# State-space share of the output projection moved into the block solve, GpSimd in the state-space tiles, attention maxima two units ahead

### Which function is being tuned?

```python
# state-space scan, per direction, chunks of 128 tokens; X is x * dt
y_diag = einsum('bclhn,bcshn,bhcls,bcshp->bclhp', C, B, exp(segsum(A)), X)
y_off = einsum('bclhn,bchpn,bhcl->bclhp', C, states, exp(A_cs))
y = y_forward + y_backward + D * xh
y_ssd = rmsnorm(y * silu(z))
# RWKV-7: S = S * w - (S kk) kka + v k, per token; y = S r; both directions
# differential attention: 4 heads, two softmax maps of 32 dimensions
x = x + g1 * (concatenate([y_ssd, y_rwkv, y_att]) @ w_out)
```

### Which lines change?

- State-space tiles: VectorE multiplied the decays by dt, added both directions, and multiplied by the inner products; it also multiplied C into the off-diagonal factors. Now GpSimd multiplies x by dt (two operations of 128x384 per tile) and C into the factors (four of 64x384); VectorE multiplies the inner products into each direction's decays (four of 128x384), and TensorE sums the directions with six more products per tile. VectorE's reading of the finished tile comes ahead of the next tile's products.
- Attention: scores and maxima run two units ahead, in halves around the transposes of the weights; the modulation products of that stretch move with them.
- Output projection: chunks 0 to 2 (24 products of 384 columns per layer) get jobs of their own, `po0` to `po7`: two ahead of the transposes of step 0, six behind its masks' products. VectorE adds each to the residual, two ahead of the block solve and six behind it. The masks of step 0 move from there into the step.
- RWKV step 0: the 24 products with the zero state are left out.

The order of the bank jobs and ScalarE's side of the attention follow; they are not shown.

```diff
...
-        diff = ar_a[:, 0:1536].rearrange("p (u t) -> p u t", u=12)
+        diff2 = [ar_a[:, at:at + 1536].rearrange("p (u t) -> p u t", u=12) for at in (0, 4608)]
         ecs2 = [ar_a[:, at:at + 1536].rearrange("p (u t) -> p u t", u=12) for at in (1536, 3072)]
-        gmat2 = [ar_a[:, at:at + 768].rearrange("p (u t) -> p u t", u=6) for at in (4608, 5376)]
+        xdt2 = [a[:, 0:768].rearrange("p (d n) -> p d n", d=2) for a in (vtok.rearrange("p t n -> p (t n)"), stg)]
...
+                for t in range(TT):
+                    if t == 0:
+                        g.wait_ge(S["dt_one"], 1)
+                        g.wait_ge(S["conv_done"], 5)
+                    if t > 1:
+                        g.wait_ge(S["bank_full"], table[f"yb{t - 2}"].n + 1)
+                    g.wait_ge(S["emptied_a"], table[f"xtr{t}"].count)
+                    for d in range(2):
+                        xs = tok[:, t, 0:384].rearrange("p (h v) -> p h v", h=6)
+                        steps = dts[:, t, 6 * d:6 * d + 6].unsqueeze(2).to_broadcast([P, 6, 64])
+                        g.tensor_tensor(xdt2[t % 2][:, d].rearrange("p (h v) -> p h v", h=6), xs, steps, ALU.mult).then_inc(S["xdt_ready"], 1)
+                        g.wait_ge(S["xdt_ready"], 2 * t + d + 1)
+                    g.wait_ge(S["emptied_a"], table[f"csr{t}2"].count)
+                    for gg in range(2):
+                        r = slice(64 * gg, 64 * gg + 64)
+                        for d in range(2):
+                            u = slice(6 * d + 3 * gg, 6 * d + 3 * gg + 3)
+                            cb_ = conv[r, 4, TOF[t]:TOF[t] + P].unsqueeze(1).to_broadcast([64, 3, P])
+                            g.tensor_tensor(ecs2[t % 2][r, u, :], ecs2[t % 2][r, u, :], cb_, ALU.mult).then_inc(S["cd_ready"], 1)
+                            g.wait_ge(S["cd_ready"], 4 * t + 2 * gg + d + 1)
...
+                    pe.wait_ge(S["g_ready"], 2 * t + 2)
+                    pe.wait_ge(S["xdt_ready"], 2 * t + 2)
                     if t == 0:
                         pe.wait_ge(S["s_ready"], 2)
                     yb = [claim(f"y{'ab'[gg]}{t}") for gg in range(2)]
                     out = [yb[h // 3][64 * (h % 2):64 * (h % 2) + 64, P * (h // 2):P * (h // 2) + P] for h in range(6)]
-                    for h in range(6):
-                        mm(out[h], tok[:, t, 64 * h:64 * h + 64], gmat2[t % 2][:, h, :], h not in (2, 5), False)
+                    for d in range(2):
+                        if d == 1:
+                            pe.wait_ge(S["emptied_v"], table[f"cb{t}1"].count)
+                        for h in range(6):
+                            mm(out[h], xdt2[t % 2][:, d, 64 * h:64 * h + 64], diff2[t % 2][:, 6 * d + h, :], d == 0 and h not in (2, 5), False)
+                    pe.wait_ge(S["cd_ready"], 4 * t + 4)
...
-                        scores((u + 1) // 2, (u + 1) % 2)
+                    if u + 2 < 2 * TT:
+                        scores(u + 2, (0, 1))
                     if u in (0, 2):
-                        q = 8 + u // 2
-                        full(ada_turn(q - 1, claim(f"at{q - 1}"), 0))
-                        arb = claim(f"ar{q}")
-                        ada_half(q, 0, arb, True)
-                    if u in (1, 3):
-                        ada_half(8 + u // 2, 1, arb)
+                        ada(8 + u // 2)
...
+                    weight_turns(u // 2, u % 2)
+                    if u + 2 < 2 * TT:
+                        scores(u + 2, (2, 3))
                     weighted_values(u // 2, u % 2)
                 low_rank("w", 1)
...
+                def scan_part(lo, hi):
+                    for m in range(lo, hi):
+                        b = claim(f"po{m}")
+                        for c in range(NJ):
+                            i = mm(b[:, 0:NT], slot2(OUT_SLOT + c // 2)[:, c % 2, P * m:P * m + P], yv[:, c, :], c == 0, c == NJ - 1)
+                        full(i)
+                for q in range(2):
+                    arrived(OUT_SLOT + q)
+                scan_part(0, 2)
                 for s in range(3):
...
+                    if s == 0:
+                        scan_part(2, KD)
...
-                    for d in range(2):
+                    for d in range(2 if s > 0 else 0):
...
-                    for d in range(2):
+                    for d in range(2 if s > 0 else 0):
...
-                outs, first, second = [], (0, 1, 2, 6, 7), (3, 4, 5)
+                outs, first, second = [], (6, 7), (3, 4, 5)
...
-                    ecs, gmat = ecs2[t % 2], gmat2[t % 2]
-                    v.wait_ge(S["emptied_a"], table[f"csr{t}2"].count)
-                    for gg in range(2):
-                        r = slice(64 * gg, 64 * gg + 64)
-                        for d in range(2):
-                            u = slice(6 * d + 3 * gg, 6 * d + 3 * gg + 3)
-                            cb_ = conv[r, 4, TOF[t]:TOF[t] + P].unsqueeze(1).to_broadcast([64, 3, P])
-                            go(TTT(ecs[r, u, :], ecs[r, u, :], cb_, ALU.mult), "cd_ready")
-                    v.wait_ge(S["e_ready"], 2 * t + 2)
                     for d in range(2):
-                        dv = diff[:, 6 * d:6 * d + 6, :]
-                        (go, do)[d](TTT(dv, dv, bc3(dts[:, t, 6 * d:6 * d + 6], 6, P), ALU.mult), "v_chain")
-                    do(TTT(gmat[:, :, :], diff[:, 0:6, :], diff[:, 6:12, :], ALU.add))
-                    for gg in range(2):
-                        b = filled(f"cb{t}{gg}")
-                        gv = gmat[:, 3 * gg:3 * gg + 3, :]
-                        go(TTT(gv, b[:, 0:P].unsqueeze(1).to_broadcast([P, 3, P]), gv, ALU.mult), "emptied_v")
-                    v.wait_ge(S["emptied_v"], table[f"cb{t}1"].count)
-                    v.wait_ge(S["cd_ready"], 4 * t + 4)
-                    tell("g_ready")
+                        v.wait_ge(S["e_ready"], 2 * t + d + 1)
+                        for gg in range(2):
+                            b = filled(f"cb{t}{gg}")
+                            gv = diff2[t % 2][:, 6 * d + 3 * gg:6 * d + 3 * gg + 3, :]
+                            go(TTT(gv, b[:, 0:P].unsqueeze(1).to_broadcast([P, 3, P]), gv, ALU.mult), "g_ready" if d == 0 else "emptied_v")
...
+                    if t + 1 < TT:
+                        decay_out(t + 1)
...
-                score_max(0)
+                score_max(0, range(4))
+                score_max(1, range(4))
...
+                    if u + 2 < 2 * TT:
+                        score_max(u + 2, (0, 1))
                     if u in (0, 2):
...
+                    if u + 2 < 2 * TT:
+                        score_max(u + 2, (2, 3))
...
+                def gated_out(name, m):
+                    b = filled(name)
+                    for n, (st, lo, hi) in enumerate(seg):
+                        go(STT(out=x_t[:, m, lo:hi], in0=b[:, lo:hi], scalar=mod[:, G1 + m, st:st + 1], in1=x_t[:, m, lo:hi],
+                               op0=ALU.mult, op1=ALU.add), "emptied_v" if n == 1 else "v_chain")
+                gated_out("po0", 0)
+                gated_out("po1", 1)
                 solve_blocks()
-                for g4 in range(4):
-                    masked(0, "L2", m_l2, g4, "l2_masked")
-                for g4 in range(4):
-                    masked(0, "M2", m_m2, g4, "m2_masked")
-                for g4 in range(4):
-                    masked(0, "M1", m_m1, g4, "m1_masked")
+                for m in range(2, KD):
+                    gated_out(f"po{m}", m)
...
-                    for g4 in range(4 if s > 0 else 0):
+                    for g4 in range(4):
...
-                        if s > 0:
-                            masked(s, "M2", m_m2, g4, "m2_masked")
+                        masked(s, "M2", m_m2, g4, "m2_masked")
...
```

More of the change, by code:

```diff
@@ L181, in job_order @@
     for t in range(TT):
-        jobs += (csr(t + 1) + cb(t + 1) if t + 1 < TT else []) + ada(5 + t) + [(f"ya{t}", "v"), (f"yb{t}", "v")]
-    sc = lambda u: [(f"sc{u // 2}{u % 2}{i}", "a") for i in range(4)]
-    jobs += [("sfin0", "a"), ("sfin1", "a")] + sc(0) + [("sn", "a")]
+        more, late = (csr(t + 1), cb(t + 1)) if t + 1 < TT else ([], [])
+        y = [(f"ya{t}", "v"), (f"yb{t}", "v")]
+        jobs += more + (ada(5 + t) + y + late if view == "emptied" else late + ada(5 + t) + y)
+    sc = lambda u, h: [(f"sc{u // 2}{u % 2}{i}", "a") for i in (2 * h, 2 * h + 1)] if u < 2 * TT else []
+    pv = lambda u: [(f"pv{u // 2}{u % 2}", "v")] if u >= 0 else []
+    lora = lambda n, d: [(f"l{n}{d}{j}", "a") for j in range(NJ)]
+    ahead = 1 if view == "emptied" else 2
+    jobs += [("sfin0", "a"), ("sfin1", "a")] + [i for u in range(ahead) for h in range(2) for i in sc(u, h)] + [("sn", "a")]
     for u in range(2 * TT):
-        jobs += sc(u + 1) if u + 1 < 2 * TT else []
+        jobs += pv(u - 1) if view == "emptied" else []
+        jobs += sc(u + ahead, 0)
+        ar = []
         if u in (0, 2):
```

(76 more changed lines are left out.)

### Where does the old version spend its time?

One profiled execution on the slowest core, in us unless ns is written; L12 is line 12 of the kernel. 1 busy time (PEld: TensorE's weight loads), 2 busy tenths in 40 slices (PEclk: granted clock), 3 DMA queues, 4 the chain that ended last, 5 costly groups with the idle time before them and its releaser, 6 DMA issues.

```text
span 1594.2 us, 29266 instructions
## 1 busy us (share of the span) xinstructions
PE 1389.8 (87%) x11779; PEld 1238.1 (78%) x11779; DVE 790.5 (50%) x1643; ACT 461.8 (29%) x890; POOL 34.6 (2%) x41
## 2 busy tenths in 40 slices
PE   5899877479998899999969997664999979999997
PEld 3699654469964899999958995444998559999996
DVE  3552686755654535222455329677465462542223
ACT  1533445523302211111133343562332022111102
POOL 1000000000000100000000000000000001000000
PEclk9999887779999899999979999876999989999998
DMA  9833351311113289999463344422110135999951
GB/s 313 276 108 117 103 201 45 118 26 29 47 39 106 52 292 294 296 292 304 160 214 104 95 133 141 152 107 39 24 53 1 38 115 155 297 295 295 296 185 40
DMA packets 200053, 238.99 MB, mean 150 GB/s; under 512 B 36116, under 2 KB 160744, under 8 KB 199736
## 3 DMA queue, kind: packets, MB, share of 16 engines
q1 hardware_dynamic: 196736, 228.35, 44.8%
q0 software_dynamic: 1664, 7.63, 1.5%
q10 hardware_dynamic: 1512, 1.08, 0.3%
HBM read 232.96 MB, written 6.44 MB: 150 GB/s over the span
## 4 chain that ended last, share of the span: by engine, by line
PE 76%; DVE 12%; ACT 4%; issue 4%; DMA 4%; SPq 1%; ACTq 0%; POOLq 0%; DVEq 0%; POOL 0%
PE ps L719 60%; PE ps L723 5%; PE ps L725 4%; PE ps L724 4%; ACT ar_a L2055 2%; PE ps L731 2%; DMA ring<-in_w_in 1%; DMA ring<-in_ada_w 1%; DVE ar_a L1536 1%; DVE ar_a L1540 1%; DVE ar_a L1525 1%; DMA h_t<-inverse_blocks 1%; DVE ar_a L1519 1%; ACT ar_a_r L2055 1%; DVE y_t L1746 1%
## 5 line engine op out<-in xcount | busy, mean ns | idle before, releaser
L719 PE MATMUL ps<-h_t,ring 128*128 128x128 f32 x2688 | 310.1, 277 | 5.0 <-ACT h_t L2055 5.0
L719 PEld LDWEIGHTS ps<-h_t,ring 128*128 128x128 f32 x2688 | 306.6, 194 | 5.4 <-issue 5.4
L719 PE MATMUL ps<-y_t,ring 128*128 128x128 f32 (+1 forms) x1600 | 240.8, 309 | 0.3
L719 PEld LDWEIGHTS ps<-y_t,ring 128*128 128x128 f32 x1600 | 201.6, 192 | 34.7 <-issue 1.8
L2055 ACT ACTIVATE ar_a<-ps 128x384 f32<-128x384 f32 (+3 forms) x198 | 79.4, 457 | 467.3 <-PE ps L719 398.0
L1991 DVE TENSOR_TENSOR ar_a<-ps,ar_a 128x256 f32<-128x256 f32 x42 | 17.8, 424 | 247.3 <-ACT ar_a L2055 247.3
L719 PE MATMUL ps<-h_t,ar_a 128*128 128x128 f32 x720 | 92.3, 286 | 38.2 <-DVE h_t L1717 38.2
L725 PE MATMUL ps<-ar_a_r,ring_r 128*128 128x384 f32 x368 | 124.2, 338 | 0.0
L719 PEld LDWEIGHTS ps<-h_t,ar_a 128*128 128x128 f32 x720 | 88.4, 201 | 39.6 <-DVE h_t L1717 38.6
L723 PE MATMUL ps<-ar_a_r,y_t_r 128*128 128x384 f32 x280 | 95.1, 340 | 2.9 <-PE ps L725 2.5
L724 PE MATMUL ps<-ar_a_r,y_t_r 128*128 128x384 f32 x280 | 93.6, 334 | 0.0
(11 more groups left out here) (328 smaller groups left out, 2091.0 us busy)
## 6 DMA issues: line engine op xcount, KB each, us to landing
ring<-in_moe_w SPq DMA_DIRECT2D x126, 1024.0 KB, 5.6
ring<-in_ada_w SPq DMA_DIRECT2D x48, 1024.0 KB, 6.0
ring<-in_w_in SPq DMA_DIRECT2D x24, 1024.0 KB, 7.1
ring<-in_w_out SPq DMA_DIRECT2D x8, 1024.0 KB, 6.9
h_t<-inverse_blocks SPq DMA_DIRECT2D x12, 384.0 KB, 4.1
inverse_blocks<-zeros POOLq DMA_DIRECT2D x1, 2322.0 KB, 12.5
cst<-shape_constants POOLq DMA_DIRECT2D x1, 1539.0 KB, 7.0
out<-ar_a POOLq DMA_DIRECT2D x3, 512.0 KB, 2.9
```

Source lines behind the costliest of these rows:

```text
L719: return pe.matmul(out, lhsT, rhs, start=start, stop=stop)
```

### How fast was the old version?

| | |
|---|---|
| median of three runs | 1594.49 us (1593.38 to 1596.89) |
| profiled execution, its own time | 1595.86 us |
| span of its trace | 1594.2 us |
| TensorE busy (matmul) | 1389.8 us, 87% |
| VectorE busy | 790.5 us, 50% |
| ScalarE busy | 461.8 us, 29% |
| GpSimd busy | 34.6 us, 2% |
| mean granted TensorE clock | 0.933 |
| chain of waits, by engine | TensorE 76%, VectorE 12%, ScalarE 4% |

### What did the forecast say?

VectorE was taken to pace the state-space tiles, TensorE alone the projection's tail. Terms of 8, 13.5, 3 and 1 us make 25.5 us per layer, 51 in two; less 6 us gave 1549 us, range 1528 to 1573.

### Faster or slower?

The edit saved 3.2% of the run time.

The change made the kernel faster: 1545.12 us, median of four runs (1541.31 to 1546.21), against 1594.33 us (1593.38 to 1596.89) beside it. The ratio is 0.9682, with a 95% interval of 0.9669 to 0.9695. The profiled execution took 1541.31 us, the fastest of the four; its span is 1539.3 us. TensorE's busy time is 1399.3 us, 9.5 us more than before, and its share rises from 87% to 91%; the span shrank around it.

A forecast was written before the change was run, and what follows sets the result against it.

The forecast's parts named there:

- a deduction of 6 us: Whole kernel: 6 us taken off for moved products running past the solve at low clock and for waits not foreseen.
- the largest term: Output projection with its moved products, including TensorE's clock at the first levels: 13.5 us per layer in all.
- the tiles: State-space tiles: VectorE loses 3.8 us per tile, 1.5 us returns to TensorE, GpSimd hides behind VectorE; 8 us per layer.
- the clock: First levels of the inverse: TensorE, kept busy, enters at full clock instead of 0.50; 1.5 us.
- the projection: Output projection: 15 products leave the tail, 9.7 us; nine leave the group norm, 2.5 of 5.9 us counted.
- step 0: RWKV step 0: 24 small products go, but 12 masks now stand in its way; 1 us.
- Moved work is free in the block solve: Block solve: the 24 moved products, 15.6 us, land where TensorE is busy for 5.3 of 25 us.
- Attention, 3 us per layer: Attention: maxima ahead shorten each unit's chain a little; 3 us per layer, an estimate without a row.
- The feared case: State-space tiles: GpSimd operations of some 3 us make 18 us per tile, ending near 1607 us; chance of slower 0.04.

### Why the prediction came out right, and which of its steps missed

The forecast was 1549 us in a range of 1528 to 1573; measured were 1545.12 us. The sum of parts was 25.5 us per layer before a deduction of 6 us for both; the medians give 24.6 us per layer (49.2 in two), and the trace of the fastest execution 27.4. The mechanism of the largest term was right. That the sum came so close is partly luck: the tiles were put 3.9 us too high and the clock 1.5 us, the projection 3.0 us too low and step 0 2.2 us, and two stretches that the forecast left alone grew by about 1 us each.

- **Main cause: matrix products moved into time in which TensorE stood idle.** The forecast said that 15 of the 24 moved products leave a tail that TensorE alone paces, at 0.65 us each, and that of nine more in the group norm 2.5 of 5.9 us count, the others covering waits. With the state-space chunks of the output projection put back at the end alone, the kernel took 1573.22 us, 27.2 us more than the change and more than half of the 49.2 us gained. The trace shows 15.2 us per layer off the path; less 9.7 us for the tail, the group norm's share was 5.5 us instead of 2.5. There were no waits to cover: in the kernel before, TensorE was busy for 49.78 of the 49.90 us ahead of the tail. That term was too small by 3.0 us.
- **Moved work is free in the block solve: right.** From the keys to the inverse's first level the kernel took 48.21 us with the moved products and 48.37 us without them; the deduction for moved products that run past the solve was not needed.
- **TensorE enters the inverse at full clock: wrong.** TensorE was busy until 5.5 us ahead of the inverse's arrival, and the granted clock went from 1.00 to 0.50 in that pause. The first level's 24 records took 5.49 us in the traces of both kernels. 1.5 us per layer were forecast and none came there. In a second execution of the change one layer took 4.42 us, but with the moved products back at the end the records took 4.61 and 5.29 us, so it isn't the moved work that brings the clock. The Trainium skill (TensorE: Matmul & The Clock Gate, What's actually happening) has the throttled state as the default, which activity releases; the fall in the pause agrees.
- **State-space tiles, 8 us per layer: the term that failed, 4.1 us.** The forecast priced GpSimd's products by their length and hid them behind VectorE; it took the two engines as independent. They aren't where both read two operands from SBUF: four products of VectorE took 3.56 instead of 1.16 us, and TensorE waited for them. With GpSimd's products left out the kernel took 1530.47 us, 15.5 us less, and the tile stage 32.15 and 30.58 us, 8.9 and 10.6 us less than before the change. So what VectorE was to save was there (three tiles at 3.8 us are 11.4, of which about 10 were counted), and GpSimd took back 5.7 us per layer in the stage; the medians give 7.8, and the difference isn't placed. It still pays: with the same products on VectorE the kernel took 1557.31 us, 11.3 us more, and the tiles were as long as before the change. The feared case, 3 us for each of GpSimd's operations, came for one operation per layer, which stood for 3.17 us; undisturbed ones took 0.83 to 1 us, within the estimated double of VectorE's 0.52, others 1.16 and 1.76.
- **Attention, 3 us per layer: right in size, though the profile seems to say 7.1.** With the maxima computed one unit ahead again the kernel took 1551.49 us, 5.5 us more, 2.8 per layer; averages over all traced layers give 4.0. The profiled execution was a favourable one: the stage took 56.22 and 56.14 us in it and 63.55 and 57.25 in a second execution of the same kernel, at a lower granted clock in the first of these layers (0.55 instead of 0.79 around the low-rank products). As the term was an estimate without a row, its fit is luck too.
- **Step 0 of the RWKV part, 1 us: too small.** The masks that now stand in the step didn't hold up TensorE; leaving out the 24 products with the zero state took 3.2 us per layer off the path, as much as they had run for (1.56 and 1.53 us). With them back the kernel took 1553.03 us, 9.1 us more than the unchanged one beside it; 2.7 us of that aren't explained.

The four parts undone one by one cost 27.2 (projection), 11.3 (GpSimd's products to VectorE), 5.5 (attention) and 9.1 us (zero products), 53.1 together, beside a gain of 49.2 us. The sum is no check on the parts, as each median carries several us of spread.

### What carries over to other kernels?

Look for a stretch that TensorE alone paces, and for another that leaves it idle with the operands already there: the products moved cost nothing here, and the gain is their count times one row's length (24 products of 0.65 us, 15.2 of 15.6 us). Before GpSimd takes work from VectorE, list what VectorE does at that time: rows with two SBUF operands get in its way, rows that read PSUM don't, so such work belongs beside evictions. And take a stage's gain from two executions at least when its granted clock lies between 0.5 and 1.0.

### What did the runs show of the hardware that I had not expected?

- VectorE and GpSimd held each other up by whole instructions. In the profiled execution of the change GpSimd stood first in both layers (3.17 us) and VectorE after it (3.56 us for four). In the change's second execution it fell otherwise, in its second layer. Timeline, VectorE:

```profile
936.17 3.23 DVE L1617 TENSOR_TENSOR h_t<-ar_b,sml 128x192 f32<-128x192 f32 x4
939.32 4.18 DVE L1617 TENSOR_TENSOR ar_a<-ar_b,sml 128x192 f32<-128x192 f32 x4
```

  Here eight products that take 2.3 us took 7.4 us. The longest single one of 0.35 us took 1.15 us in the profiled execution.
- On GpSimd 64x384 elements took 0.99 us and 128x384 took 0.83 us: half the partitions were not cheaper. The two products differ in their operands as well, so what makes the 64-partition one longer stays open.
- The stretch of attention and low-rank products took one of two courses, 56 to 57 or 62 to 64 us from the y products to the keys, also within one execution. The Trainium skill (TensorE: Matmul & The Clock Gate, What's actually happening) says that the count of matmuls run at the low clock varies from run to run; the 4.1 and 6.0 us that the same 19 records took here agree.
